# Token sums, first-pair copies and activation splits re-assigned between three engines in a feed-forward stage

### Which function is being tuned?

```python
FFN_DIM = 2816                      # D_MODEL = 1024
def rmsnorm_2(x, g):
    return x * lax.rsqrt(jnp.mean(x * x, axis=-1, keepdims=True) + NORM_EPS) * g
def modulate(h, shift, scale):
    return h * (1 + scale) + shift
def swiglu(h, w_gate, w_up, w_down):
    return (jax.nn.silu(h @ w_gate) * (h @ w_up)) @ w_down
def half_ffn(t, m, j):
    h = modulate(rmsnorm_2(t, norm_g[l, j]), m[3 * j], m[3 * j + 1])
    return t + 0.5 * m[3 * j + 2] * swiglu(h, ...)
for l in range(DEPTH):
    ...
    x, ctx = half_ffn(x, m_lat, 0), half_ffn(ctx, m_ctx, 0)
    ...                             # Fourier mixing (l = 0), retention (l = 1)
    x = half_ffn(x, m_lat, 2)       # ctx too, except in the last layer
```

### What does the change do?

The token sums T1 and T3 go to GpSimd, tile group by tile group as the norm delivers them, into SBUF; their low parts are made there too. T2 and T4 stay on VectorE in PSUM, and ScalarE no longer turns a block of tokens into PSUM. ScalarE's copies for the first two weight pairs, and the weight sums and low parts that go with them, stand in another order; the second classic tile comes later. In one of the norms TensorE takes the last tiles chunk by chunk only from the sixth on. In the norm a one-element Silu is run ahead of the second half. For 10 of the 22 activation tiles ScalarE copies the tile to PSUM, and VectorE subtracts from there; GpSimd makes 12 low parts. Tiles 0 and 1 get their high parts within the last paired iterations. Buffers of the modulation units move, and their loads start later.

```diff
-LOW_BY_POOL = (0, 1, 2, 4, 7, 10, 13, 16)
+LOW_BY_POOL = (0, 1, 2, 3, 4, 6, 7, 9, 10, 12, 14, 15)
...
 # ScalarE, start of a paired up stage
-                turn_b12(0)
-                turn_b12(1)
-                t_highs(0, 4)
+                t_highs((1, 0))
                 e.wait_ge(chunk_done, 1 + m0 + 1)
                 a11(0, 0)
+                t_highs((2, 0), (1, 1), (2, 1))
                 a12(0, 0)
-                t_highs(4, 8)
                 classic(0)
-                e.wait_ge(t_split, 8 * f + 8)
+                t_highs((3, 0), (3, 1), (4, 0), (4, 1))
+                e.wait_ge(t_split, 4 * f + 4)
                 sum_high(0, 0, 2)
+                product(0, 0)
+                keep_p1(0)
                 sum_high(0, 0, 3)
+                classic(1)
+                sum_high(0, 0, 1)
...
 # ScalarE, end of it
+                def psum_and_high(*tiles):
+                    for t in tiles:
+                        k = LOW_BY_DVE.index(t)
...
+                        e.activation(copy_bank(k), act[:, t, :], ACT.Copy)
+                        act_high(t)
...
+                iteration(NS - 3, 1, True, (0,))
+                iteration(NS - 2, 0, False, (1,))
...
-                act_high(0, 1)
+                act_high(2, 3)
                 product(n, 1)
                 keep_u2(n, 1)
-                act_high(2, 3)
...
                 act_high(4)
+                psum_and_high(5)
+                act_high(6)
...
 # GpSimd, start of a paired up stage
+                def token_sum(i, part, ready):
...
+                    e.wait_ge(kept, 2 * KT * f + ready)
+                    e.tensor_tensor(t_sum[i][:, k1, :], in0, in1, ALU.subtract).then_inc(t_summed_p, 1)
...
-                pair(0, 0)
-                pair(1, 1)
+                sum3(0, 0)
+                sum1(0, 0)
+                sum2(0, 0)
+                for i, part, ready in T_SUMS[f]:
+                    token_sum(i, part, ready)
+                low_a11(0, 0)
+                token_low(*T_LOWS_BY_POOL[0])
+                low_a12(0, 0)
+                for i, part in T_LOWS_BY_POOL[1:]:
+                    token_low(i, part)
+                sum4(0, 0)
+                sum3(1, 1)
...
 # VectorE, end of it
-                        e.tensor_tensor(al[:, t, :], act[:, t, :], ah[:, act_high_at(t), :].bitcast(F32), ALU.subtract)\
-                            .then_inc(tile_low_d, 1)
+                        e.tensor_tensor(al[:, t, :], copy_bank(LOW_BY_DVE.index(t)), ah[:, act_high_at(t), :].bitcast(F32),
+                                        ALU.subtract).then_inc(tile_low_d, 1)
...
 # VectorE, start of it
-                for k in range(4):
-                    t_sum(k)
-                t_low(0)
...
+                for i, part in T_LOWS_BY_DVE:
+                    token_sum(i, part)
+                token_low(2, 0)
+                token_low(2, 1)
                 classic(0)
+                token_low(4, 0)
+                token_low(4, 1)
                 low_s2(0, 0)
                 low_s3(0, 0)
+                classic(1)
                 low_s1(0, 0)
-                classic(1)
...
 # TensorE, norm ahead of the first paired up stage
-            chunk_trio(m0, 0, n_split.now + 4 + KT, True, after_out, nothing, None, True, RING)
+            chunk_trio(m0, 0, n_split.now + 4 + KT, True, after_out, nothing, None, 5, RING)
```

More of the change, by code:

```diff
@@ L67 @@
 CTX_FROM_LAST = 8
-T_ORDER = ((0, 3), (0, 1), (1, 3), (1, 1), (0, 2), (1, 2), (0, 4), (1, 4))
+T_SUMS = (((3, 0, 6), (3, 1, 8), (1, 0, 10), (1, 1, 12)),) + (((1, 0, 10), (1, 1, 12), (3, 0, 14), (3, 1, 16)),) * 2
+T_HIGHS = ((1, 0), (2, 0), (1, 1), (2, 1), (3, 0), (3, 1), (4, 0), (4, 1))
+T_LOWS_BY_POOL = ((1, 0), (3, 0), (3, 1), (1, 1))
+T_LOWS_BY_DVE = ((2, 0), (2, 1), (4, 0), (4, 1))
 def act_high_at(f):
-    return (f + AREA_S) % FT
+    return (20, 21, 16, 17, 18, 19)[f] if f < 6 else f - 6
 QK, VN, GATE, MIXG, BR, OUT = 24, 12, 8, 24, 8, 8
@@ L293, in program @@
         sums = at("weight_sums", [P, 4, HALF], F32, late + AREA_S * tile)
+        cond_first = at("cond_first", [P, 2, 2 * T], F32, late + AREA_COND * tile)
         cond_second = at("cond_second", [P, 2, 2 * T], F32, sq_at)
-        ada_up = [at(f"ada_up{j}", [P, 2 * T], F32, (sq_at if j // 2 else late + AREA_ADA * tile) + j % 2 * tile)
-                  for j in range(ADA_BUFFERS)]
-        ada_down = [at(f"ada_down{j}", [P, 2 * T], F32, h_at + (4 + j) * tile) for j in range(ADA_BUFFERS)]
+        t_sum = {i: at(f"t{i}_sum", [P, KT // 2, T], F32, late + (AREA_T[i] + 2) * tile) for i in (1, 3)}
+        ada_own = at("ada_up", [P, 2, 2, T], F32, sq_at)
+        ada_lent = at("ada_up_lent", [P, 4, 2 * T], F32, h_at)
+        ada_kept = at("ada_down", [P, ADA_BUFFERS, 2, T], F32, h_at + 4 * tile)
+        ada_up = [ada_own[:, 0, :, :], ada_own[:, 1, :, :], ada_lent[:, 0:2, T:2 * T], ada_lent[:, 2:4, T:2 * T]]
+        ada_down = [ada_kept[:, j, :, :] for j in range(ADA_BUFFERS)]
         halves_of_mod = at("halves_of_mod", [P, FFN_ROWS, 2], F32, late + 2 * FT * tile)
@@ L439, in program @@
         kept = sem("plain_h_kept")
-        b_turned = sem("b12_in_psum")
         t_summed = sem("t_summed")
+        t_summed_p = sem("t_summed_by_pool")
+        t_split_p = sem("t_split_by_pool")
         t_high = sem("t_high")
@@ L814, in to_hh, with table_for_silu @@
                 return flat(hh, k, T * q, T)
+            def table_for_silu():
+                e.activation(top8[:, 0:1], eps[:, :], ACT.Silu)
             def table_for_sqrt():
@@ L899, in rest @@
                     fourth(later[nxt], widths)
+                    if keep_plain:
+                        table_for_silu()
                     for k in second:
@@ L1088, in a22, with t_highs @@
                     in_psum_and_high(5 * n + 4, 5 * par + 4, raw_half(2 * par + 1, 1), AT_A22)
[L1090 to L1099, removed]
+                def t_highs(*which):
+                    for i, part in which:
+                        b = slice(2 * part, 2 * part + 2)
+                        if i in (1, 3):
+                            n = [x[0:2] for x in T_SUMS[f]].index((i, part))
+                            e.wait_ge(t_summed_p, 4 * f + n + 1)
+                            e.activation(th[i][:, b, :], t_sum[i][:, b, :], ACT.Copy).then_inc(t_high, 1)
+                        else:
+                            e.wait_ge(t_summed, 4 * f + T_LOWS_BY_DVE.index((i, part)) + 1)
+                            e.activation(th[i][:, b, :], both(t_place(part, i), 2), ACT.Copy).then_inc(t_high, 1)
                 def classic(p):
@@ L1124, in product, with act_high, iteration @@
                     e.wait_ge(st_done, base + 6 * n + 1 + k)
-                def iteration(n, par, last_a11):
+                def act_high(*tiles):
+                    for t in tiles:
+                        e.activation(ah[:, act_high_at(t), :], act[:, t, :], ACT.Copy).then_inc(tile_high, 1)
+                def psum_and_high(*tiles):
+                    for t in tiles:
+                        k = LOW_BY_DVE.index(t)
+                        if k < 2:
+                            e.wait_ge(lo_sum, c0 + 5 * NS)
+                        else:
+                            e.wait_ge(tile_low_d, len(LOW_BY_DVE) * f + k - 1)
+                        e.activation(copy_bank(k), act[:, t, :], ACT.Copy)
+                        act_high(t)
+                def iteration(n, par, last_a11, early=()):
                     nxt = 1 - par
@@ L1142, in iteration @@
                     silu_lat(n, par)
+                    for t in early:
+                        e.wait_ge(emptied_d, 4 + later[f"up{f}"][1] + 2 * CLASSIC)
+                        act_high(t)
                     product(n, 6)
@@ L1160, in up @@
                 sum_high(0, 0, 2)
+                product(0, 0)
+                keep_p1(0)
                 sum_high(0, 0, 3)
+                classic(1)
+                sum_high(0, 0, 1)
+                product(0, 2)
+                keep_u2(0, 0)
+                a11(1, 1)
+                sum_high(0, 0, 4)
+                product(0, 4)
+                keep_u4(0)
+                a22(0, 0)
+                a12(1, 1)
                 e.wait_ge(cond_in, 16 * LAYERS + 32 * f + 16)
                 e.activation(cond_halves(0), cond_first[:, :, :], ACT.Silu).then_inc(c_silu, 1)
-                e.wait_ge(chunk_done, 1 + m0 + 3)
@@ L1165, in up @@
-                sum_high(0, 0, 1)
-                sum_high(0, 0, 4)
-                classic(1)
[L1168 to L1180, removed]
+                sum_high(1, 1, 2)
@@ new lines, in up @@
+                sum_high(1, 1, 3)
+                sum_high(1, 1, 1)
+                product(0, 5)
+                keep_p1(1)
+                a11(2, 0)
+                silu_lat(0, 0)
+                product(0, 6)
+                silu_ctx(0)
+                sum_high(1, 1, 4)
+                e.wait_ge(chunk_done, 1 + m1 + 2)
+                a22(1, 1)
```

(104 more changed lines are left out.)

81 lines of the change are left out of this document (34 added, 47 removed).

### What does the profiler show before the change?

How to read it: one execution, slowest core, us unless ns; L and a number is a source line. 1 busy time by engine, 2 the same in 40 slices (tenths; PEclk the granted TensorE clock), 3 DMA queues, 4 the chain that set the end, 5 groups by cost and what they waited for, 6 DMA issues and landing times.

```text
span 2217.2 us, 46722 instructions
## 1 busy us (share of the span) xinstructions
PE 2147.7 (97%) x15636; PEld 2006.7 (91%) x15644; DVE 1330.8 (60%) x3025; ACT 1259.8 (57%) x2301; POOL 1470.7 (66%) x903
## 2 busy tenths in 40 slices
PE   8999999999999989998999899999989999999999
PEld 8899998999899978878999788999968988999999
DVE  6644367444677797677778975777874510334223
ACT  5455453555788862426888524888832423665444
POOL 6775887659587774424777644677754644468997
PEclk9999999999999999999999999999999999999999
DMA  8943479524444437512445464345456423325555
GB/s 299 271 164 105 148 255 270 209 95 145 142 147 160 163 113 241 169 47 91 153 162 168 143 230 136 115 152 165 139 191 193 168 89 105 96 99 177 184 182 156
DMA packets 130472, 356.66 MB, mean 161 GB/s; under 512 B 15144, under 2 KB 23848, under 8 KB 129968
## 3 DMA queue, kind: packets, MB, share of 16 engines
q1 hardware_dynamic: 130352, 355.08, 48.6%
HBM read 347.40 MB, written 1.05 MB: 157 GB/s over the span
## 4 chain that ended last, share of the span: by engine, by line
PE 79%; DVE 8%; issue 4%; POOL 4%; ACT 3%; DMA 1%; SPq 0%; DVEq 0%; POOLq 0%; ACTq 0%
PE ps L2927 9%; PE ps L2929 8%; PE ps L2928 8%; PE ps L2629 8%; PE ps L2631 8%; PE ps L2630 8%; PE ps L3022 5%; PE ps L3024 5%; PE ps L3023 5%; POOL w_low L1478 3%; DVE act_low L2176 3%; PE ps L2678 2%; PE ps L2679 2%; PE ps L2680 2%; PE ps L2800 1%
## 5 line engine op out<-in xcount | busy, mean ns | idle before, releaser
L1478 POOL TENSOR_TENSOR w_low<-raw,w_high 128x1024 fp32r<-128x1024 f32 (+3 forms) x422 | 919.6, 2192 | 525.7 <-ACT w_high L769 521.7
L769 ACT ACTIVATE w_high<-raw 128x1024 fp32r<-128x1024 f32 (+3 forms) x415 | 401.7, 971 | 554.8 <-PE ps L3024 220.1
L2629 PE MATMUL ps<-h_high,w_high 128*128 128x256 f32 (+2 forms) x1448 | 427.6, 295 | 6.4 <-POOL w_low L1478 5.5
L2630 PE MATMUL ps<-h_low,w_high 128*128 128x256 f32 (+2 forms) x1448 | 417.8, 289 | 0.0
L2631 PE MATMUL ps<-h_high,w_low 128*128 128x256 f32 (+2 forms) x1448 | 417.6, 288 | 0.0
L2629 PEld LDWEIGHTS ps<-h_high,w_high 128*128 128x128 f32 x1448 | 272.9, 188 | 15.7 <-issue 5.4
L2630 PEld LDWEIGHTS ps<-h_low,w_high 128*128 128x128 f32 x1448 | 273.0, 189 | 5.2
L2631 PEld LDWEIGHTS ps<-h_high,w_low 128*128 128x128 f32 x1448 | 273.0, 189 | 5.0
L2927 PE MATMUL ps<-t_high,w_high 128*128 128x256 f32 x960 | 268.7, 280 | 7.9 <-DVE w_low L2123 7.6
L2928 PE MATMUL ps<-t_low,w_high 128*128 128x256 f32 x960 | 268.1, 279 | 0.0
L2929 PE MATMUL ps<-t_high,w_low 128*128 128x256 f32 x960 | 268.1, 279 | 0.0
(11 more groups left out here) (310 smaller groups left out, 5352.1 us busy)
## 6 DMA issues: line engine op xcount, KB each, us to landing
raw<-in_w_dram SPq DMA_DIRECT2D x216, 512.0 KB, 3.5
raw<-in_wu_dram SPq DMA_DIRECT2D x176, 512.0 KB, 4.3
ada_up<-in_ada_dram SPq DMA_DIRECT2D x120, 256.0 KB, 2.6
ada_down<-in_ada_dram SPq DMA_DIRECT2D x120, 256.0 KB, 3.7
raw<-in_wd_dram SPq DMA_DIRECT2D x64, 384.0 KB, 3.2
raw<-in_wd_dram SPq DMA_DIRECT2D x64, 320.0 KB, 3.3
ada<-in_ada_dram SPq DMA_DIRECT2D x24, 512.0 KB, 6.1
raw<-in_wv_dram SPq DMA_DIRECT2D x24, 408.0 KB, 7.1
```

Of the source, the lines that this page charges most:

```text
L769: e.activation(wh[:, c % RING, at_:at_ + w], raw[:, c % RING, 0:w], ACT.Copy).then_inc(hi_done, 1)
L1478: e.tensor_tensor(wl[:, c % RING, at_:at_ + w], raw[:, c % RING, 0:w], wh[:, c % RING, at_:at_ + w].bitcast(F32), ALU.subtract).then_inc(l ...
L2629: e.matmul(ps[:, bank, to:to + n], wh[:, j, w], hi, start=(first and t == tiles[0]), stop=False)
L2630: e.matmul(ps[:, bank, to:to + n], wh[:, j, w], low, start=False, stop=False)
```

### What were the times without the change?

| What | Value |
|---|---|
| Median of three runs | 2215.51 us |
| Profiled execution, its own time | 2218.95 us |
| Its span in the trace | 2217.2 us |
| TensorE matmul busy | 2147.7 us (97%) |
| GpSimd busy | 1470.7 us (66%) |
| VectorE busy | 1330.8 us (60%) |
| ScalarE busy | 1259.8 us (57%) |
| Chain that ended last, shares | PE 79%, DVE 8%, issue 4%, POOL 4%, ACT 3%, DMA 1% |

### Did it help?

The kernel now needs 1.6% less time.

| | Before | After |
|---|---|---|
| Median of five runs each | 2216.41 us | 2185.57 us |
| Range of the runs | 2212.09 to 2228.57 us | 2174.25 to 2190.99 us |
| Ratio after / before, 95% interval | | 0.9842, 0.9813 to 0.9872 |
| Profiled execution, its own time | 2218.95 us | 2174.25 us |
| Its span in the trace | 2217.2 us | 2172.5 us |

The change makes the kernel about 35 us faster (0.0158 x 2216.41; the interval of the ratio is 28 to 41 us, and the two medians themselves lie 30.8 us apart).

A forecast was written before the change was run, and what follows sets the result against it. TensorE, busy 97% at full granted clock, was taken to bound the kernel; 14 us (down starts), 5 us (pair starts) and 2 us (norm), less 2 us for token sums, gave 19 us: 2196.0 us, likely 2184.0 to 2211.0.

The forecast's parts named there:

- the starts of the down projection: Three starts where TensorE waits 17.6 us for low parts made by VectorE; 14 us of it expected back.
- the starts of the paired products: TensorE waits 7.6 us for the first weight low parts; token sums on GpSimd and new order return 5 us.
- 2 us from the norm: Taking the norm by tile should return about 2 of the 6.8 us waited there.
- token sums on GpSimd: Ahead of the first pair, GpSimd's slower token sums were to cost about 2 us.
- just keep up: Down starts: GpSimd's 12 tiles about 19 us, ScalarE about 20 us, against TensorE's 25.8 us for 66 first matmuls.
- GpSimd as the new late engine: Slower case: GpSimd late by some 4 us at each of six starts, about 2240 us; chance 0.03 (slower by over 1%).

### Why was the prediction right in its kind and too small in size?

The prediction forecast 19 us of gain: 14 us from the starts of the down projection, 5 us from the starts of the paired products, 2 us from the norm, less 2 us for token sums on GpSimd. The kernel gained about 35 us (ratio 0.9842, 28 to 41 us; the medians are 2216.41 and 2185.57 us).

**The main cause** was named rightly: low parts of the activations at the three down starts. The first 66 matmuls of a down projection took 23.9, 25.3 and 23.9 us before and 16.2, 16.1 and 16.1 us after, 24.6 us less in all. With this part of the change alone these stretches took 16.1 to 16.2 us and the kernel 2198.03 us against 2219.26 us, ratio 0.9917, a gain of 18 us (11 to 26 us). With this part alone undone they took 23.9 to 25.7 us and the kernel lost 16 us (about 9 us either way). So it is shown that the down starts carry a large part of the gain; their share, 24.6 of 35 us by the traces and about half by the runs, is known less well.

**The step that failed is the size of that term**, 14 us forecast against 24.6 us by the traces. The prediction took the 17.6 us listed as TensorE's wait for all that could be won, and priced the 66 matmuls at 0.39 us each, 25.8 us, so that ScalarE and GpSimd "just keep up". But 0.39 us is how long one matmul of 512 columns is in the pipeline, not how far apart two of them start. Further into the same projection, this window of the changed kernel holds 134 matmuls in 30 us (windows; the first count is TensorE's):

```profile
830.00:860.00 30.00, 30.00 (x134) 24.83 (x133) 24.84 (x73) 8.64 (x12) 16.29 (x10) 1.00 0.81 270
```

That is 0.224 us each, so 66 need 14.8 us and three starts 44.3 us. They took 73.0 us before: 28.7 us were lost, and 18.0 us of that were visible as idle time of TensorE. The rest was hidden behind matmuls still draining: TensorE counts as busy for 17.9 us of a start whose matmuls need 14.8 us. A look at the stretch would have shown it: it was 23.9 us long, less than the 25.8 us that the prediction thought necessary. The Trainium skill's page "TensorE: Matmul & The Clock Gate", in its section "Wait — 56ns, not 53.3ns?", times matmuls from start to start as well and gives about 216 ns for 512 columns; this trace has 224 ns.

**Why VectorE was slow** was not in the prediction beyond its price, and the runs show it. With both engines subtracting operands from SBUF, a low part took 1.74 us on VectorE and 1.58 us on GpSimd on average; with VectorE's operand in PSUM, 0.69 and 1.29 us. The trace of before has both prices side by side: the last two low parts of each start took VectorE 0.68 us, GpSimd having nothing left to run, and the first three took GpSimd 1.29 to 1.31 us, VectorE having no low part yet; beside each other GpSimd took 1.73 to 1.75 us and VectorE mostly 1.77 to 2.34 us. The Trainium skill's page "SBUF — State Buffer", section "Who interferes with whom", says that a VectorE instruction with two SBUF inputs contends with a GpSimd instruction that reads SBUF; this case agrees, in both directions.

**But the source alone gives about half of it.** With VectorE back on SBUF and the new shares kept, a down start took 20.3 us. With VectorE on PSUM and the old shares of 8 and 14 tiles, it took 20.5 us, since 14 copies kept ScalarE busy for 19.7 us of it and its copies of the next weights came 2.9 us late. Together they give 16.1 us. The prediction had ScalarE's work at about 20 us and let it just keep up: with ten copies it does, with fourteen it does not. The two tiles split early were in both of these kernels; what they give by themselves is not shown.

**At the starts of the pairs** the prediction expected 5 us less waiting for the first weight low part. That wait did go (7.6 us to none), but a Silu of the first pair now comes 3.2 us late in each stage, and the first 126 matmuls of the half products take 60.2 us instead of 56.8 us. What was won lies ahead of them, in the 288 matmuls of norm and classic tiles: 135.0 us before, 121.4 us after. The prediction had 2 us for that. Two things were missed. First, while TensorE stopped at every normed tile, it was granted a clock of 0.96 on average over those stretches, against 1.00 after; full speed here is the 2.4 GHz level and the stretches hold time at 1.2 GHz. Of 135.0 us, 0.04 is 5.4 us, the most that the clock can have cost there. Second, norm order and new start stand in series: with the chunk order put back alone the 288 matmuls took 134.6 us, with the old start put back alone 133.7 us, with both put back 135.8 us. With the new order and the old start, TensorE waits 13.9 us in all for the classic tiles, whose Silu on ScalarE stood behind eight high parts of token sums; with the new start and the old order, it stops at the norm's tiles again and the granted clock falls to between 0.92 and 0.96. Counted one by one the two are worth almost nothing, together 13.6 us, or 10 us with the later Silu taken off, where the prediction had 5 us (5 and 2, less 2). What the early Silu in the norm adds, which takes 1.28 us of table load from ahead of each stage's first classic Silu, was not tried by itself.

**GpSimd as the new late engine**, the way in which the prediction saw the time end slower, did not come about: in the paired down projections TensorE waits 2.6 us for its weight low parts and 0.2 us for its activation low parts, and nowhere for token sums.

### What carries over to other kernels?

Size a start-up loss as elapsed time of a fixed set of matmuls less their number times the spacing seen in steady state; the listed wait, and the busy time, hide more than a third of it here (10.7 of 28.7 us). Before two engines split elementwise work with operands in SBUF, compare one instruction's time alone and beside the other engine: a copy to PSUM of 0.59 us on a third engine bought 1.05 us on VectorE and 0.29 us on GpSimd. When two waits follow each other ahead of the same product, try removing both: removing one shows the other.

### What did the runs show of the hardware?

In these profiles TensorE has two paces at the same granted clock, and a long loop keeps the one that it starts with. In the profile of the kernel with the activation splits alone, two windows of 120 us inside the same loop body, in the first count the matmuls:

```profile
1060.00:1180.00 120.00, 120.00 (x1021) 120.00 (x1021) 93.63 (x220) 100.97 (x206) 92.38 (x74) 1.00 0.49 161
1440.00:1560.00 120.00, 120.00 (x1061) 120.00 (x1060) 96.65 (x228) 104.66 (x215) 96.56 (x77) 1.00 0.49 163
```

Both show TensorE busy throughout at full granted clock, yet 118 ns and 113 ns per matmul; such a paired stage takes 184.0 us or 177.4 us behind its first 126 matmuls. By the start times of the matmuls, all 24 such stages of the eight profiles (three in each) kept one pace from the first step of 150 matmuls to the last in the loop, 20 the short one and 4 the long one. Which pace a stage falls into changed from profile to profile: in the kernel before the third stage had the long one (183.5 us against 176.9 us in the first two), in the changed kernel none had it (177.4 us each). Over the three stages that is 5.0 of the 44.7 us by which the profiled executions before and after differ, and no part of the change is seen to explain it. Another 4.4 us lie ahead of the first paired stage's norm, which took 555.3 us before and, in four kernels with the same code up to there, 550.9 to 554.6 us. The two paces are also a likely reason why the runs of most of these kernels spread over 7 to 25 us, and why ratios and windows of the experiments disagree by up to 11 us; this was not shown, and what sets the pace was not tried.
